# Reciprocal roots of the rows, spread to all partitions through rows in HBM in place of products on TensorE

## The chip, the cores and the metric

The kernel runs on all 8 cores of one Trainium2 chip. Every core works alone on its own 256 of the 2048 tokens; nothing is exchanged between cores. The metric is the device time in microseconds (us) of the slowest core. The kernel before takes 594.41 us (median of 3 runs, 594.39 to 594.86).

A core has TensorE (PE, its weight loads shown apart as PEld), VectorE (DVE), ScalarE (ACT), GpSimd (POOL) and SyncE (SP). Each runs its own instructions in order, and they wait for each other through semaphores. Here SP issues every DMA, in the order of its program: a wait on SP holds back all transfers that stand behind it.

## The reference, cut to what matters

One transformer layer: a differential attention beside a pooling branch, a cross attention to 256 memory rows, and an MLP. The change touches two places where a normalised row is needed with the tokens along the free dimension.

```python
def _rmsnorm(x, g):
    y = xf * lax.rsqrt(jnp.mean(xf * xf, axis=-1, keepdims=True) + EPS)
    return (y * g.astype(jnp.float32)).astype(x.dtype)

h = _rmsnorm(x, norm_mix_pre[l])
proj = h @ w_in[l]
q, k, v = ...                       # columns 0 to 1535 of proj, rope on q and k
u = proj[..., 3 * ATTN_WIDTH:]
o_attn = ...                        # causal differential attention, rmsnorm per head
o_pool = _multiscale_pool(u, pool_w[l], pool_scale[l])   # means over 2, 4, 8, 16 tokens
x = x + _rmsnorm(jnp.concatenate([o_attn, o_pool], axis=-1) @ w_out[l], norm_mix_post[l])
h = _rmsnorm(x, norm_cross_pre[l])
m = _rmsnorm(mem, norm_mem[l])
ckv = m @ w_ckv[l]                  # keys and values of the cross attention
...                                 # cross attention, then relu(h @ w_up)**2 @ w_down
```

## The kernel before, in words

**Tiles and precision.** The tokens are the keys of all 16 tiles of 128 rows, and the core's own 2 tiles of 128 queries, each with 16 rows of halo for the pooling windows (`OWN` = 2 x 144 = 288). Every operand of a product is held as a high and a low part in the format fp32r; `product` (lines 156 to 158) issues three matmuls for one. ACT writes the high part, DVE the low part.

**The norm.** x is multiplied with the weights unnormalised, and the result is scaled by 1/rms of its token afterwards. ACT squares a row tile (`row_square`, `square`, L662) and accumulates it into a column of `mean_sq`; POOL adds eps and raises it to the power -1/2 (`inverse_rms`, L595 and L598). The result stands in a column of `rstd`: one number per partition, the token being the partition. For q, k and v that is the form that is needed.

**Where another form is needed.** Two products have the tokens along the free dimension, and need the numbers along a row, the same row in all partitions. First `u`, the input of the pooling, computed channels by tokens (`pool_input`, stage t = 4) and scaled on DVE by `own_rstd_b` (`u_scale`, L1085, stage t = 5). Second the memory `mem_raw`, loaded transposed and normalised in place on DVE by `mem_rstd_b` (`m_norm`, L1167, 8 instructions in the tail of the key stages).

**How the row is made before.** DVE multiplies the identity by the column of `rstd` (`diagonal`, L1119): three diagonals for the core's own rows, after the rotation of q in stage t = 3, and two for the memory. PE multiplies a matrix of ones with each diagonal (L1508 to L1510 at the end of `pool_input`; L1625 ahead of `keys(TILES - 1)`), which puts the row into PSUM in all partitions, in bank 7 and in bank 6. ACT copies it to SBUF (L819, L858). Semaphores: `diag_done`, `spread_mm`, `spread_copied`.

**The order of the work.** It is written out by hand. PE goes through stages t = 0 to 12 (`keys(t)`, transposition of the rotated keys, `vals(t)`, with q in stage 2, the pooling input in stage 4, the pooling product in stage 7, and from stage 8 on the attention of the first query tile in between), then a tail with the last three key tiles, the attention of the second query tile, cross attention and MLP. The transposition of the last rotated keys, `k_transpose(TILES - 1)`, comes in the tail after half of `vals(TILES - 3)`.

**SP's queue around the change.** In its prologue: the last quarter of the input weights (`w_load(W_U)`, L464, 4 DMAs), then the four vectors of lambda and `subln_gain` (L526, L527), then the loop over t = 4 to 15 with the transposed tile (`tile_load`, L468), the row tile (`row_load`, L489, one buffer: it waits for the square of the tile before), and the two rope tables (`table_load`, L481 and L482). After the loop the transposed memory (L544) and the stream of weights.

Of the kernel before, what the change touches and what calls it, by code (L numbers as in the profile page):

```python
# [16 lines left out]
F32 = mybir.dt.float32  # L17
# [165 lines left out]
def build(nc, a, out):  # L183
    with ExitStack() as stack:
# [12 lines left out]
        def place(name, region, at, *shape, dtype=F32):  # L197

            return shaped(nc.alloc_sbuf_tensor_at(name, [P, int(np.prod(shape))], dtype, offset=region + 4 * at)[:, :], shape)
# [33 lines left out]
        diag = place("diag", SIDE, 11776, 3, P)  # L233
# [17 lines left out]
        mem_diag = place("mem_diag", VALUES, 7936, 2, P)  # L251
# [97 lines left out]
        diag_done, spread_mm, spread_copied = sem("diag_done"), sem("spread_mm"), sem("spread_copied")  # L349
# [47 lines left out]
        SPREAD_BANK = 7  # L397
# [57 lines left out]
        with nc.Block() as block:  # L455

            @block.sync
            def _(sp):
# [65 lines left out]
                w_load(W_U)  # L524
                for n, name in enumerate(("lambda_q1", "lambda_k1", "lambda_q2", "lambda_k2")):
                    sp.dma_start(lam_in[:, n], a[name].partition_broadcast(P)).then_inc(lam_in_done, 16)  # L526
                sp.dma_start(sub_gain[:], a["subln_gain"].partition_broadcast(P)).then_inc(lam_in_done, 16)  # L527
                for t in range(4, TILES):
                    if t > 4:
                        tile_load(t)  # L530
                    row_load(("key", t))
                    table_load(t)
                    if t == U_AFTER + 2:
                        sp.wait_ge(u_mm, 1)
                        sp.dma_start(pw_raw, a["pool_w"].rearrange("g p n -> p g n")).then_inc(pool_in, 16)
                        sp.dma_start(inv_count, a["inv_count"].partition_broadcast(P).rearrange(
                            "p (g r n) -> p g r n", g=GROUPS, n=P)).then_inc(pool_in, 16)
                        sp.dma_start(mask, a["mask"]).then_inc(mask_in, 16)
                    if ("mem", t - MEM_AFTER) in STAT:
                        row_load(("mem", t - MEM_AFTER))  # L540

                sp.wait_ge(x_lo_done, 2 * TILES)
# [99 lines left out]
            def _(act):  # L642
# [152 lines left out]
                for t in range(TAIL):  # L795
# [21 lines left out]
                    if t == U_AFTER + 1:  # L817
                        act.wait_ge(spread_mm, 1)
                        act.activation(own_rstd_b, ps[:, SPREAD_BANK, :OWN], ACT.Copy).then_inc(spread_copied, 1)  # L819
                        act.wait_ge(small_in, 16 * 7)  # L820
# [36 lines left out]
                act.wait_ge(spread_mm, 2)  # L857
                act.activation(mem_rstd_b, ps[:, AT_BANK, :MEM], ACT.Copy).then_inc(spread_copied, 1)  # L858
# [158 lines left out]
            def _(dve):  # L1017
# [63 lines left out]
                def u_scale():  # L1081
                    dve.wait_ge(u_mm, 1)
                    dve.wait_ge(spread_copied, 1)
                    for g in range(GROUPS):
                        done = dve.tensor_tensor(u_a[:, g].rearrange("p r n -> p (r n)"), ps[:, U_BANK[g], :OWN],  # L1085
                                                 own_rstd_b, ALU.mult)
                    done.then_inc(u_scaled, 1)
# [28 lines left out]

                def diagonal(target, stat, rows=P):
                    dve.wait_ge(rstd_done, stat + 1)
                    dve.tensor_scalar(target, ident[:rows, :rows], rstd[:rows, stat:stat + 1], None, ALU.mult  # L1119
                                      ).then_inc(diag_done, 1)  # L1120
# [89 lines left out]
                for t in range(TAIL):  # L1210
# [4 lines left out]
                    if t == Q_AFTER + 1:  # L1215
# [4 lines left out]
                        diagonal(diag[:, 0], STAT["own", 0])  # L1220
                        diagonal(diag[:, 1], STAT["own", 1])
                        diagonal(diag[:2 * HALO, 2, :2 * HALO], STAT["own", 2], 2 * HALO)
# [56 lines left out]
                for n in range(MT):  # L1279
                    diagonal(mem_diag[:, n], STAT["mem", n])  # L1280
# [3 lines left out]
                dve.wait_ge(spread_copied, 2)  # L1284
# [176 lines left out]
            def _(pe):  # L1461
# [33 lines left out]
                def pool_input():  # L1495
# [9 lines left out]
                    pe.wait_ge(const_done, 3)  # L1505
                    pe.wait_ge(diag_done, 3)
                    for r in range(2):
                        pe.matmul(ps[:, SPREAD_BANK, r * SPAN:r * SPAN + HALO], ones[:2 * HALO],  # L1508
                                  diag[:2 * HALO, 2, r * HALO:(r + 1) * HALO], start=True, stop=True)
                        last = pe.matmul(ps[:, SPREAD_BANK, r * SPAN + HALO:(r + 1) * SPAN], ones[:], diag[:, r], start=True,  # L1510
                                         stop=True)
                    last.then_inc(spread_mm, 1)
# [61 lines left out]
                for _ in range(WARM_UP):  # L1574
                    pe.matmul(ps[:, SPREAD_BANK, :P], ones[:], ones[:], start=True, stop=True)

# [45 lines left out]
                pe.wait_ge(diag_done, 3 + MT)  # L1622
                pe.wait_ge(aT_copied, A_STEPS)
                for n in range(MT):
                    last = pe.matmul(ps[:, AT_BANK, n * P:(n + 1) * P], ones[:], mem_diag[:, n], start=True, stop=True)  # L1625
                last.then_inc(spread_mm, 1)
# [7 lines left out]
                pe.wait_ge(spread_copied, 2)  # L1634
# [310 lines left out]
```

## Time and profile before

| what | value |
|---|---|
| median of 3 runs | 594.41 us (594.39 to 594.86) |
| profiled execution: its time / span of the slowest core | 593.24 us / 591.5 us |
| spans of the 8 cores | 589.4 to 591.5 us |
| mean granted TensorE clock of the cores | 0.995 to 0.999 of full speed |
| PE, DVE, ACT, POOL busy | 98%, 64%, 52%, 6% of the span |
| PE's share of the chain that ended last | 95% |

The profile covers one execution on the slowest core. Its span runs from the first to the last instruction; the execution's time is 1.7 us longer. "Busy" of an engine is the time in which it worked on any instruction. The chain is followed back from the last instruction, at each step to what released it; its pieces add up to the span, so a piece shows what an instruction cost the path, not how long it ran. A matmul's duration overlaps with the next one's. SPq in a timeline is SP's queue: there the duration is that of issuing a DMA, not of the transfer.

### The profile page before, as it was taken

The numbers are of one execution on the slowest core, as the hardware profiler recorded it, in microseconds if no ns is written. First come the engines' busy times: TensorE is split into PE (matmuls) and PEld (weight loads), VectorE is DVE, ScalarE is ACT, GpSimd is POOL, SyncE is SP. The second block draws the span as 40 slices with busy tenths as digits, with TensorE's granted clock in tenths as the row PEclk, the third lists the DMA queues.
The fourth block names the chain that finished last, engine by engine and source line by source line (L and its number), as shares of the span: only waits on it lengthen the run. The fifth ranks groups of instructions, "written<-read, shape, count | busy, mean of one in ns | idle before, by whom it ended". The sixth has DMA issues, their size and how long they took to land.

```text
span 591.5 us, 8251 instructions; the slowest of 8 cores (589.4 to 591.5 us)
## 1 busy us (share of the span) xinstructions
PE 582.3 (98%) x3268; PEld 507.9 (86%) x3268; DVE 380.6 (64%) x554; ACT 309.3 (52%) x507; POOL 36.2 (6%) x83
## 2 busy tenths in 40 slices
PE   8999999999999999999999999999999999999996
PEld 7888898888788888899988999988888888888884
DVE  4775953845656578687865866656775755655634
ACT  5676741453565435767664755545645535435322
POOL 0004010001010100000002010000000000000001
PEclk9899999999999999999999999999999999999999
DMA  7998326222323242123558494552566465465301
GB/s 229 334 298 243 108 75 145 96 76 77 106 87 106 76 148 71 65 80 142 175 196 271 144 284 143 137 183 72 177 247 218 142 220 208 142 227 200 143 0 72
DMA packets 28534, 91.12 MB, mean 154 GB/s; under 512 B 7984, under 2 KB 9008, under 8 KB 21712
## 3 DMA queue, kind: packets, MB, share of 16 engines
q1 hardware_dynamic: 28496, 90.60, 46.5%
q8 instruction: 26, 0.43, 0.3%
q14 instruction: 12, 0.10, 0.0%
HBM read 89.54 MB, written 1.05 MB: 153 GB/s over the span
## 4 chain that ended last, share of the span: by engine, by line
PE 95%; DMA 1%; DVE 1%; SPq 1%; ACT 0%; issue 0%; DVEq 0%; POOLq 0%; POOL 0%; ACTq 0%
PE banks L156 23%; PE banks L158 23%; PE banks L157 23%; PE banks L1835 9%; PE banks L1837 5%; PE banks L1559 4%; PE banks L1549 2%; PE banks L1539 2%; PE banks L1540 2%; DMA keys_raw<-in_w_in 1%; PE banks L1516 1%; PE banks L1694 1%; PE banks L1779 0%; SPq L473 0%; SPq L476 0%
## 5 line engine op out<-in xcount | busy, mean ns | idle before, releaser
L1300 DVE TENSOR_TENSOR ring_lo<-raws,ring_hi 128x2048 fp32r<-128x2048 f32 x52 | 117.6, 2288 | 33.5 <-ACT ring_hi L776 33.5
L156 PE MATMUL banks<-w_lo,x_hi 128*128 128x512 f32 x256 | 101.9, 398 | 1.9 <-DVE w_lo L1021 1.9
L158 PE MATMUL banks<-w_hi,x_lo 128*128 128x512 f32 x256 | 100.6, 393 | 0.0
L776 ACT ACTIVATE ring_hi<-raws 128x2048 fp32r<-128x2048 f32 x52 | 98.0, 1915 | 5.1 <-DMA raws<-in_stream 2.9
L157 PE MATMUL banks<-w_hi,x_hi 128*128 128x512 f32 x256 | 100.3, 392 | 0.0
L1835 PE MATMUL banks<-hT,ring_hi 128*128 128x512 f32 x240 | 60.0, 391 | 0.0
L156 PEld LDWEIGHTS banks<-w_lo,x_hi 128*128 128x128 f32 x256 | 48.6, 190 | 11.9 <-issue 2.2
L158 PEld LDWEIGHTS banks<-w_hi,x_lo 128*128 128x128 f32 x256 | 48.3, 189 | 10.3
L157 PEld LDWEIGHTS banks<-w_hi,x_hi 128*128 128x128 f32 x256 | 48.6, 190 | 9.7
L1835 PEld LDWEIGHTS banks<-hT,ring_hi 128*128 128x128 f32 x240 | 44.0, 188 | 8.4
L156 PE MATMUL banks<-ring_lo,act_hi 128*128 128x512 f32 x128 | 50.0, 391 | 0.0
L157 PE MATMUL banks<-ring_hi,act_hi 128*128 128x512 f32 x128 | 50.0, 390 | 0.0
L158 PE MATMUL banks<-ring_hi,act_lo 128*128 128x512 f32 x128 | 49.8, 389 | 0.0
L1001 ACT ACTIVATE up_part<-banks 128x512 f32<-128x512 f32 x15 | 8.9, 597 | 62.1 <-PE banks L1837 62.1
L1033 DVE TENSOR_TENSOR x_lo<-x_raw,x_hi 128x512 fp32r<-128x512 f32 x32 | 20.8, 686 | 27.0 <-ACT x_hi L671 26.9
L698 ACT ACTIVATE kst<-banks 64x512 fp32r<-64x512 f32 x32 | 18.9, 591 | 36.1 <-PE banks L1516 35.9
L1837 PEld LDWEIGHTS banks<-hT,ring_lo 128*128 128x128 f32 x240 | 32.7, 190 | 2.4
L1837 PE MATMUL banks<-hT,ring_lo 128*128 128x256 f32 x240 | 33.5, 282 | 0.0
L1443 DVE TENSOR_TENSOR up_sum<-banks,up_part 128x512 f32<-128x512 f32 x15 | 10.4, 690 | 33.8 <-ACT up_part L1001 33.8
L158 PEld LDWEIGHTS banks<-ring_hi,act_lo 128*128 128x128 f32 x128 | 24.0, 188 | 5.1
L156 PEld LDWEIGHTS banks<-ring_lo,act_hi 128*128 128x128 f32 x128 | 24.1, 188 | 4.6
L157 PEld LDWEIGHTS banks<-ring_hi,act_hi 128*128 128x128 f32 x128 | 24.1, 188 | 4.4
(225 smaller groups left out, 1204.4 us busy)
## 6 DMA issues: line engine op xcount, KB each, us to landing
raws<-in_stream SPq DMA_DIRECT2D x52, 1024.0 KB, 6.6
x_row<-in_x SPq DMA_DIRECT2D x16, 512.0 KB, 5.8
x_raw<-in_xT SPq DMA_DIRECT2D x14, 512.0 KB, 5.0
keys_raw<-in_w_in SPq DMA_DIRECT2D x12, 512.0 KB, 9.0
keys_raw<-in_w_in SPq DMA_DIRECT2D x8, 256.0 KB, 7.2
own_raw<-in_own_xT SPq DMA_DIRECT2D x4, 288.0 KB, 12.3
x_raw<-in_xT SPq DMA_DIRECT2D x4, 256.0 KB, 4.9
own_rows<-in_own_x SPq DMA_DIRECT2D x1, 1024.0 KB, 9.4
```

Of the source, the lines that this page charges most:

```text
L156: pe.matmul(out, w_hi, x_lo, start=start, stop=False)
L157: pe.matmul(out, w_hi, x_hi, start=False, stop=False)
L158: return pe.matmul(out, w_lo, x_hi, start=False, stop=stop)
L698: done = act.activation(kst[part, c:COMPS:2, t], by_block(ps[part, 2]), ACT.Copy)
L776: act.activation(ring_hi[ring_slot(j)], raws[raw_slot(j)], ACT.Copy).then_inc(ring_hi_done, 1)
L1033: dve.tensor_tensor(x_lo[x_buffer(t)][:, ks], raw_rows(t)[:, ks], f32(x_hi[x_buffer(t)][:, ks]), ALU.subtract).then_inc(x_lo_done, 1)
L1300: dve.tensor_tensor(ring_lo[ring_slot(j)], raws[raw_slot(j)], f32(ring_hi[ring_slot(j)]), ALU.subtract).then_inc(ring_lo_done, 1)
L1539: pe.matmul(ps[:, bank], q1[r][:, c, h], keys, start=True, stop=False)
L1540: pe.matmul(ps[:, bank], q2[r][:, c, h], keys, start=False, stop=True).then_inc(scores_mm, 1)
L1559: last = pe.matmul(block_, aT(step)[:, j], v_all[:, 4 * n + j, h * VD:(h + 1) * VD], start=(n == 0 and j == 0), stop=(n == CHUNKS[r] - 1 a ...
L1835: pe.matmul(up_banks(n)[:, i], hi[:, k, cols], hT[:, k], start=(k == 0), stop=False)
L1837: last = pe.matmul(up_banks(n)[:, i, :TOK], lo[:, k, cols], hT_hi[:, k], start=False, stop=(k == KD - 1))
```

## The change

The numbers go from the column of `rstd` to a row in HBM by DMA, and from there to all partitions by a second DMA that repeats the row. The diagonals on DVE, the matmuls with ones on PE, the copies on ACT and their semaphores are gone. SP gets the DMAs: four short ones for the own rows and one that reads them back, in the prologue around the loads of lambda; two for the memory's rows in stage t = 12 and one that reads them back after the loop. `u_scale` and `m_norm` wait for the landing of the second DMA.

```diff
-        diag = place("diag", SIDE, 11776, 3, P)
-        mem_diag = place("mem_diag", VALUES, 7936, 2, P)
+        own_rstd_row = nc.dram_tensor("own_rstd_row", (OWN,), F32, kind="Internal").ap()
+        mem_rstd_row = nc.dram_tensor("mem_rstd_row", (MEM,), F32, kind="Internal").ap()
@@ SP, prologue
                 w_load(W_U)
+                sp.wait_ge(rstd_done, STAT["own", 2] + 1)
+                for r in range(2):
+                    stat, halo = STAT["own", r], STAT["own", 2]
+                    sp.dma_start(own_rstd_row[r * SPAN:r * SPAN + HALO], rstd[r * HALO:(r + 1) * HALO, halo:halo + 1]
+                                 ).then_inc(own_row_out, 16)
+                    sp.dma_start(own_rstd_row[r * SPAN + HALO:(r + 1) * SPAN], rstd[:, stat:stat + 1]).then_inc(own_row_out, 16)
                 for n, name in enumerate(("lambda_q1", "lambda_k1", "lambda_q2", "lambda_k2")):
                     sp.dma_start(lam_in[:, n], a[name].partition_broadcast(P)).then_inc(lam_in_done, 16)
                 sp.dma_start(sub_gain[:], a["subln_gain"].partition_broadcast(P)).then_inc(lam_in_done, 16)
+                sp.wait_ge(own_row_out, 64)
+                sp.dma_start(own_rstd_b, own_rstd_row.partition_broadcast(P)).then_inc(own_rstd_in, 16)
                 for t in range(4, TILES):
...
+                    if t == TAIL - 1:
+                        sp.wait_ge(rstd_done, STAT["mem", MT - 1] + 1)
+                        for n in range(MT):
+                            stat = STAT["mem", n]
+                            sp.dma_start(mem_rstd_row[n * P:(n + 1) * P], rstd[:, stat:stat + 1]).then_inc(mem_row_out, 16)
+
+                sp.wait_ge(mem_row_out, 16 * MT)
+                sp.dma_start(mem_rstd_b, mem_rstd_row.partition_broadcast(P)).then_inc(mem_rstd_in, 16)
                 sp.wait_ge(x_lo_done, 2 * TILES)
@@ ACT
-                        act.wait_ge(spread_mm, 1)
-                        act.activation(own_rstd_b, ps[:, SPREAD_BANK, :OWN], ACT.Copy).then_inc(spread_copied, 1)
...
-                act.wait_ge(spread_mm, 2)
-                act.activation(mem_rstd_b, ps[:, AT_BANK, :MEM], ACT.Copy).then_inc(spread_copied, 1)
@@ DVE
-                    dve.wait_ge(spread_copied, 1)
+                    dve.wait_ge(own_rstd_in, 16)
...
-                        diagonal(diag[:, 0], STAT["own", 0])
-                        diagonal(diag[:, 1], STAT["own", 1])
-                        diagonal(diag[:2 * HALO, 2, :2 * HALO], STAT["own", 2], 2 * HALO)
...
-                for n in range(MT):
-                    diagonal(mem_diag[:, n], STAT["mem", n])
...
-                dve.wait_ge(spread_copied, 2)
+                dve.wait_ge(mem_rstd_in, 16)
@@ PE
-                    pe.wait_ge(const_done, 3)
-                    pe.wait_ge(diag_done, 3)
-                    for r in range(2):
-                        pe.matmul(ps[:, SPREAD_BANK, r * SPAN:r * SPAN + HALO], ones[:2 * HALO],
-                                  diag[:2 * HALO, 2, r * HALO:(r + 1) * HALO], start=True, stop=True)
-                        last = pe.matmul(ps[:, SPREAD_BANK, r * SPAN + HALO:(r + 1) * SPAN], ones[:], diag[:, r], start=True,
-                                         stop=True)
-                    last.then_inc(spread_mm, 1)
...
-                pe.wait_ge(diag_done, 3 + MT)
                 pe.wait_ge(aT_copied, A_STEPS)
-                for n in range(MT):
-                    last = pe.matmul(ps[:, AT_BANK, n * P:(n + 1) * P], ones[:], mem_diag[:, n], start=True, stop=True)
-                last.then_inc(spread_mm, 1)
...
-                pe.wait_ge(spread_copied, 2)
```

Two places of the programs show the move. A row is an instruction with its line, its output and its inputs. First PE between `pool_input` of stage 4 and `keys(5)`: the rows that both programs have stand without a sign, those of before alone with a minus.

```order
 L157 MATMUL banks<-own_hi,w_hi_7_80 128x288
 L158 MATMUL banks<-own_hi,w_lo_7_112 128x288
-L1508 MATMUL banks<-diag,ones 128x16
-L1510 MATMUL banks<-diag,ones 128x128
-L1508 MATMUL banks<-diag,ones 128x16
-L1510 MATMUL banks<-diag,ones 128x128
 L156 MATMUL banks<-w_lo_0_81,x_hi_123 128x512
 L157 MATMUL banks<-w_hi_0_49,x_hi_123 128x512
```

The last product of the pooling input is now followed at once by the first of `keys(5)`.

Second SP, from the last weights of the prologue to the next transposed tile, with what each row waits for. Before:

```order
L464 DMA keys_raw<-in_w_in 128x2x512 x3
L526 DMA lam_in<-in_lambda_q 128x64
L526 DMA lam_in<-in_lambda_k 128x64
L527 DMA sub_gain<-in_subln_gain 128x128
L489 DMA x_row<-in_x 128x1024 [waits ms_done]
L481 DMA tables<-in_rope_cos 128x64 [waits rope_done]
L482 DMA tables<-in_rope_sin 128x64
L468 DMA x_raw<-in_xT 128x2x512 [waits x_lo_done]
```

And now, where the numbers of lines are those of the changed kernel:

```order
L465 DMA keys_raw<-in_w_in 128x2x512 x3
L529 DMA own_rstd_row<-rstd 16x1 [waits rstd_done]
L531 DMA own_rstd_row<-rstd 128x1
L533 DMA lam_in<-in_lambda_q 128x64
L533 DMA lam_in<-in_lambda_k 128x64
L534 DMA sub_gain<-in_subln_gain 128x128
L536 DMA own_rstd_b<-own_rstd_row 128x288 [waits own_row_out]
L490 DMA x_row<-in_x 128x1024 [waits ms_done]
L482 DMA tables<-in_rope_cos 128x64 [waits rope_done]
L483 DMA tables<-in_rope_sin 128x64
L469 DMA x_raw<-in_xT 128x2x512 [waits x_lo_done]
```

The pairs of rows for the lambda vectors and for `own_rstd_row` each stand once here and are issued twice. The row tile of stage 4 (`x_row`) and all behind it now come after two waits, one for POOL and one for the landing of the four short writes.

## Rows read from the trace of the kernel before

**Rows 1.** The page: busy time, share of the span and instructions of each engine.
```profile
PE 582.3 (98%) x3268; PEld 507.9 (86%) x3268; DVE 380.6 (64%) x554; ACT 309.3 (52%) x507; POOL 36.2 (6%) x83
```

**Rows 2.** The page: the chain that ended last, by engine.
```profile
PE 95%; DMA 1%; DVE 1%; SPq 1%; ACT 0%; issue 0%; DVEq 0%; POOLq 0%; POOL 0%; ACTq 0%
```

**Rows 3.** Waits of PE: us in total, times, longest.
```profile
PE banks L156 <- DVE w_lo L1021: 1.9, 1, 1.9
...
PE banks L1549 <- DVE keys_raw L1157: 0.5, 1, 0.5
```

**Rows 4.** The chain at the end of `pool_input`: start us, us, what.
```profile
92.57 0.32 PE banks L1508 x2
92.89 0.42 PE banks L1510 x2
93.31 0.32 PE banks L1508 x2
93.63 0.42 PE banks L1510 x2
```

**Rows 5.** The chain ahead of `keys(TILES - 1)`.
```profile
216.99 0.45 PE banks L1625 x4
```

**Rows 6.** Stretch 90 to 105 us: PE, PEld, DVE, ACT, POOL busy, PEclk, DMA share, GB/s.
```profile
90.00:105.00 15.00, 15.00 (x79) 12.73 (x78) 6.83 (x12) 1.60 (x3) 0.00 (x0) 1.00 0.69 163
```

**Rows 7.** Timeline of DVE: start us, us, instruction, idle before and its end.
```profile
75.19 1.28 DVE L1033 TENSOR_TENSOR x_lo<-x_raw,x_hi 128x512 fp32r<-128x512 f32 x2
...
94.60 1.55 DVE L1085 TENSOR_TENSOR u_a<-banks,own_rstd_b 128x288 f32<-128x288 f32 x4 [11.00 <-ACT own_rstd_b L819]
```

**Rows 8.** Timeline of SP's queue, 48 to 63 us: start us, issuing time, DMA.
```profile
48.95 0.71 SPq L526 DMA_DIRECT2D lam_in<-in_lambda_q  x1
...
51.81 0.43 SPq L489 DMA_DIRECT2D x_row<-in_x  x1
...
62.54 0.38 SPq L468 DMA_DIRECT2D x_raw<-in_xT  x1
```

**Rows 9.** Timeline of POOL: the root of the halo rows.
```profile
49.78 0.54 POOL L598 TENSOR_TENSOR rstd<-mean_eps,minus_half 32x1 f32<-32x1 f32 x1
```

**Rows 10.** Timeline of ACT, 67 to 70 us: square of stage 4's rows, copy of v.
```profile
67.39 1.04 ACT L662 ACTIVATE x_row<-x_row 128x1024 f32<-128x1024 f32 x1
...
68.55 0.69 ACT L730 ACTIVATE v_all<-banks,rstd 128x512 f32<-128x512 f32 x1
```

**Rows 11.** The chain: PE's transposition ahead of `vals(4)`, and that of the last keys.
```profile
73.95 0.44 PE banks L1516 x4
...
227.49 0.44 PE banks L1516 x4
```

**Rows 12.** DMA issues: KB each, median us from issue to landing.
```profile
sub_gain<-in_subln_gain SPq DMA_DIRECT2D x1, 64.0 KB, 9.9
```

**Rows 13.** Landing times of `x_row`, 18 DMAs of 512 KB.
```profile
DMA to landing us min/median/max: 3.4/5.6/13.0
```

**Rows 14.** Landing times of the rope tables, 32 DMAs of 32 KB.
```profile
DMA to landing us min/median/max: 1.6/3.3/11.8
```

**Rows 15.** The page, DMA queue: packets, MB, share of 16 engines.
```profile
q1 hardware_dynamic: 28496, 90.60, 46.5%
```

**Rows 16.** Timeline of SP's queue, 181 to 214 us.
```profile
181.35 0.43 SPq L482 DMA_DIRECT2D tables<-in_rope_sin  x1
...
192.53 0.38 SPq L468 DMA_DIRECT2D x_raw<-in_xT  x1
...
211.13 0.43 SPq L482 DMA_DIRECT2D tables<-in_rope_sin  x1
...
213.50 0.33 SPq L544 DMA_DIRECT2D mem_raw<-in_memT  x1
```

**Rows 17.** Timeline of DVE, 219 to 226 us.
```profile
219.55 3.26 DVE L1167 SCALAR_TENSOR_TENSOR mem_raw<-mem_raw,gain_mem,mem_rstd_b 128x256 f32<-128x256 f32 x8 [0.17 <-DMA mem_raw<-in_memT]
222.96 0.75 DVE L1049 SCALAR_TENSOR_TENSOR rotated<-banks,rstd,tables 128x512 f32<-128x512 f32 x1
...
224.53 0.69 DVE L1061 TENSOR_TENSOR rotated<-rotated,rope_b 128x512 f32<-128x512 f32 x1
```

More of the change, by code:

```diff
@@ L348, in build @@
         q_mm, u_mm, k_mm, v_mm = sem("q_mm"), sem("u_mm"), sem("k_mm"), sem("v_mm")
-        diag_done, spread_mm, spread_copied = sem("diag_done"), sem("spread_mm"), sem("spread_copied")
+        own_row_out, own_rstd_in = sem("own_row_out"), sem("own_rstd_in")
+        mem_row_out, mem_rstd_in = sem("mem_row_out"), sem("mem_rstd_in")
         rope_step, rope_done = sem("rope_step"), sem("rope_done")
@@ L396, in build @@
         Q_BANK = (6, 7)
-        SPREAD_BANK = 7
+        WARM_BANK = 7
         def k_bank(t):
@@ L1115, in pool_means @@
                     done.then_inc(pooled_step, 1)
[L1117 to L1120, printed above, removed]
                 def row_max(row, ns=None):
@@ L1574, in _ @@
                 for _ in range(WARM_UP):
-                    pe.matmul(ps[:, SPREAD_BANK, :P], ones[:], ones[:], start=True, stop=True)
+                    pe.matmul(ps[:, WARM_BANK, :P], ones[:], ones[:], start=True, stop=True)
                 for k in range(KD):
```

## The prediction

> **What bounds the kernel now.** I read the shares of busy time first, then the chain that ended last, then PE's waits, and only then the neighbourhood of the edited lines. PE is busy 98% of the span, the next engine 64% [rows 1], and PE holds 95% of the chain [rows 2]. In the whole span PE waits for another engine twice worth the name, 1.9 us in the first weights and 0.5 us in the attention [rows 3]. So the kernel is a row of matmuls: what leaves PE's program leaves the time, unless its going uncovers a wait. What leaves ACT or DVE is worth nothing by itself.
>
> **PE, own rows.** Four matmuls of the program, each executed as two instructions, go from the end of `pool_input`. In the chain they are 0.32 + 0.42 + 0.32 + 0.42 = 1.48 us [rows 4], from 92.57 to 94.05. PE is granted its full clock there (2.4 GHz, 1.00 [rows 6]), so this is their price at the speed at which the rest runs too. The next in PE's program is `keys(5)`, which needs the low part of tile 5: done at 75.19 + 1.28 = 76.47 [rows 7], 16 us before 92.57. Nothing is late there, so the 1.48 us is a true gain on PE.
>
> **PE, memory rows.** Two matmuls, as four instructions: 0.45 us [rows 5]. Behind them stands `keys(15)`. It needs the low part of tile 15, which is what SP awaits ahead of the memory's load, issued at 213.50 [rows 16]: so that was done 3.5 us before 216.99. Sum on PE: 1.48 + 0.45 = 1.93 us.
>
> **ACT and DVE.** The two copies on ACT and the five diagonals on DVE cost nothing now and give nothing back, as both engines wait for PE around them; in `u_scale` DVE waits 11.00 us [rows 7], first for PE's product, then for the matmuls and the copy. Now it may start near 92.7 in place of 94.60, 1.9 us sooner. PE's next needs of DVE move forward by 1.5 us, so DVE's reserve there is no smaller. I count 0.
>
> **SP, own rows.** This is where the change can cost. SP would now reach the new wait where it issued the lambda vectors, at 48.95 [rows 8]. POOL finishes the last root at 49.78 + 0.54 = 50.32 [rows 9], so SP stands 1.4 us. Then nine issues (four short writes, five old loads) at some 0.5 us each, the lambda loads' own rate (from 48.95 to 51.81 for five and their gaps, 0.57 each [rows 8]): writes issued by about 52.6, the rest by 55.5. Then SP stands until the four writes have landed; call that time T. The queue was full just then: the load of `sub_gain`, issued amid the same traffic, took 9.9 us [rows 12]. No write of a column to HBM is in this trace, so I bound it by landings: from 1.6 us, the shortest of a table [rows 14], to 13.0, the longest of a row tile [rows 13]. I take 9, near `sub_gain`, since the same weights stand ahead in the queue: T = 61.6; by the two ends T = 55.5 (SP is not free before) and 65.6.
>
> Behind SP's wait stand: the read-back `own_rstd_b`, the row tile of stage 4 (issued at 51.81 before), two tables, then the transposed tile 5 (62.54 [rows 8]). At T = 61.6 the row tile goes out near 62.2 and lands 5.6 us later [rows 13], at 67.8, where ACT wants it at 67.39 [rows 10]: ACT is late by 0.4 us. That is covered: behind the square ACT has the copy of v, finished at 68.55 + 0.69 = 69.24 [rows 10], for which PE asks only at 73.95 + 0.44 = 74.39 [rows 11]. So there are 5.15 us of cover, and the row tile may land until 67.39 + 5.15 = 72.5, which puts the point at T = 72.5 - 5.6 - 0.6 = 66.3. Even the far end, 65.6, stays under it. The transposed tile 5 slips from 62.54 to some 63.6, and is first used by ACT after the split of the next weights, behind 69.24. Cost 0. The read-back lands by T + 0.6 + 13.0 at the worst, 79.2, and DVE asks at 92.57: 13 us of cover.
>
> Here a rule of the Trainium skill differs from the row. The page "DMA: Bandwidth & Descriptors" (section Anatomy of one DMA) gives a transfer a fixed cost of about 2.0 us whatever its size, most of it the receipt of the write, longest where the target is HBM. By it alone the writes would have landed before SP is free at 55.5, and by the row T is 61.6; the sum is the same, only the reserve ahead of 66.3 differs.
>
> **SP, memory rows.** The two writes go out behind the tables of stage 12, issued until 181.78, and SP was then idle until 192.53 [rows 16]: 10.7 us for two issues of half a microsecond. The read-back leaves after the last table, 211.13 + 0.43 = 211.56; the writes have had 29 us. With the own rows' gain of 1.48 the read-back leaves at 210.1, and the memory's load behind it waits for tile 15, 213.50 - 1.48 = 212.0, so the new issue delays it by nothing. DVE's `m_norm` began at 219.55, when the memory landed [rows 17]; that becomes 218.1. The row must land within 218.1 - 210.1 = 8.0 us to stay hidden; the median of a table is 3.3 and the longest 11.8 [rows 14]. Then 3.26 us of `m_norm`, and DVE starts the last rotation at 218.1 + 3.4 = 221.5, ends it at 221.5 + (224.53 + 0.69 - 222.96) = 223.8, and PE asks for it at 227.49 [rows 11] - 1.93 = 225.56. 1.8 us of cover remain. Cost 0.
>
> **Sum.** 593.24 (the profiled execution; its span is 591.5) - 1.93 = 591.3. This execution lay 1.2 us under the median of the runs, 594.41, so against the median the forecast is 594.41 - 1.93 = 592.5 us, a gain of 0.32%.
>
> **Rivals.**
>
> A, slower: SP held too long by the four writes. They are 288 packets of 4 bytes. The mean packet of this trace keeps an engine for 0.465 x 16 x 591.5 / 28496 = 0.154 us [rows 15]; 18 packets on each of 16 engines are then 2.8 us beyond their place in the queue. That is for packets of 3 KB. Were a 4-byte write to HBM four times as dear, 11 us come on top of 9: T = 52.6 + 20 = 72.6, 6.3 us behind the point of 66.3. The copy of v is late by that, PE stands in `vals(4)`, and the time is 594.41 + 6.3 - 1.9 = 598.8. It decides from T = 66.3 on, and makes the kernel slower than before by 0.2% from T = 69.4 on. Against it: nothing near such a landing is in the trace. For it speaks a rule of the Trainium skill, "DMA: Bandwidth & Descriptors", Specifications: a transfer of less than 512 B makes the DMA engine read, modify and write. No row here shows such a write.
>
> B, no change: the memory's read-back comes late. At the longest landing of a table, 11.8 us, it is there at 221.9 and not 218.1; the last rotation ends 3.8 us later, at 227.6, PE waits 2.0 us, and the 1.93 is gone: 594.5. It decides from a landing of 9.8 us on. Against it: nothing but tables and a row tile of some microseconds before is in that queue.
>
> C, part of the gain given back: PE comes 1.5 to 1.9 us sooner to every later wait, and where DVE or ACT were just in time with work not started by PE, some of it is lost. Two places run close: the 0.5 us wait [rows 3], and the last rotation above. In both DVE's chain starts from a matmul, so it moves along with PE. If half of it is lost: 593.5, a gain of 0.16%.
>
> D, the loss of the memory matmuls is swallowed by a wait behind them and only 1.48 counts: 592.9, still faster.
>
> **How the numbers follow.** Forecast and D together 0.70 (faster by 0.20 to 0.36%); A 0.07, of which nearly all slower; B 0.06; C 0.12. The remaining 0.05 is for a change of layout that the profile does not show, to either side. A measurement of this kernel can tell about 0.2%, 1.2 us, from no change (the runs before spread over 0.5 us). Faster 0.71, same 0.21, slower 0.08. The likeliest case's own range is 591.6 to 593.3 (the sum, and half a microsecond to a microsecond of scatter between executions). To hold 8 in 10 it reaches over C and B but not to A: 591.3 to 594.6.
>
> **What would show it.** In the profile after: no PE rows at the end of `pool_input`, `keys(5)` directly behind, near 92.6; `u_scale` near 92.7, released by PE; no new wait of PE in the list of its waits. The four writes land before 66, and the row tile of stage 4 goes out near 62 instead of 51.81. The last `k_transpose` starts near 225.6. I am wrong if PE shows a wait in `vals(4)` (A), if DVE's `m_norm` is released by the read-back and not by the memory (B), or if PE's later stages are not 1.9 us earlier with none of these (C).

## The result and the profile after

The changed kernel takes 617.12 us (median of 3 runs) against 594.63 us before: a ratio of 1.0376, 95% interval 1.0352 to 1.0400. The forecast was 592.5 us. In some executions of any kernel here a part of the chip runs at a lower clock (a fourth one of the changed kernel, at 629.9 us); ratios and times leave such executions out, and where the profiled one was such (e6_late) the rows are from the undisturbed half.

The page of the changed kernel, with the answers to [rows 1] and [rows 2]:

```profile
span 615.3 us, 8225 instructions; the slowest of 8 cores (602.4 to 615.3 us)
PE 585.0 (95%) x3256; PEld 508.2 (83%) x3256; DVE 380.0 (62%) x549; ACT 308.1 (50%) x505; POOL 35.0 (6%) x83
...
PE 80%; DMA 11%; DVE 4%; SPq 2%; ACT 2%; issue 1%; POOL 0%; DVEq 0%; POOLq 0%; ACTq 0%
PE banks L156 19%; PE banks L157 19%; PE banks L158 19%; PE banks L1825 9%; DMA x_row<-in_x 5%; PE banks L1827 5%; DMA own_rstd_row<-rstd 4%; PE banks L1554 3%; DMA keys_raw<-in_w_in 2%; PE banks L1544 2%; PE banks L1534 2%; PE banks L1535 
```

(SP's queue is SPq. "PE banks L156" is a matmul of line 156 that writes to PSUM.) PE is still the chain's largest part, but DMA went from 1% to 11%, and two transfers are named: the short write of the own rows and a row tile. Line numbers are those of the changed kernel, some lines off those of before. PE's waits on the slowest core, against [rows 3]:

```profile
PE banks L156 <- ACT v_all L747: 12.7, 1, 12.7
PE banks L1554 <- ACT keys_raw L723: 5.3, 1, 5.3
PE banks L1544 <- DVE keys_raw L1165: 1.8, 2, 1.3
```

The first stands in `vals(4)`, where PE asks for the copy of v that the prediction gave 5.15 us of cover; the second and third in the attention of stage 12. Over the 8 cores PE waits 13.7 to 24.6 us in all, before 2.3 to 3.6.

**The first stall.** SP's queue from the last old load of the prologue on (compare [rows 8]), and under it what SP waited for:

```profile
57.35 0.48 SPq L534 DMA_DIRECT2D sub_gain<-in_subln_gain  x1
76.51 0.33 SPq L536 DMA_DIRECT2D own_rstd_b<-own_rstd_row  x1
76.88 0.43 SPq L490 DMA_DIRECT2D x_row<-in_x  x1
```

```profile
SPq L536 <- DMA own_rstd_row<-rstd: 18.7, 1, 18.7
```

The chain of the same stretch (start us, us, what) shows the write on the path from its issue to SP's release, then the row tile, then the copy of v:

```profile
54.55 21.94 DMA own_rstd_row<-rstd
...
76.88 9.05 DMA x_row<-in_x
...
87.13 0.70 ACT v_all L747
```

So the prediction's T is 76.5 on this core and not 61.6, and the row tile goes out 25.1 us later than the 51.81 of before. ACT (compare [rows 10]) squares the tile at 85.95 in place of 67.39:

```profile
85.95 1.06 ACT L679 ACTIVATE x_row<-x_row 128x1024 f32<-128x1024 f32 x1 [17.68 <-DMA x_row<-in_x]
```

This is not the whole of it. T is 63.5 to 76.6 over the 8 cores, and PE's wait in `vals(4)` does not follow it: it is 10.2 to 15.3 us everywhere. Core 7 has the earliest T, 63.5, inside the prediction's bounds and before the point of 66.3. All four of its writes had landed, its row tile was issued at once, and still took 19.7 us to land (17.1 and 18.1 us on cores 4 and 2, with T = 65.5 and 67.3; 7.1 to 10.1 us on the five cores with T from 71.0 on). Core 7's SP and ACT, and two stretches of it, where the engines for DMA moved 4 and 3 GB/s with the tile outstanding:

```profile
63.50 0.33 SPq L536 DMA_DIRECT2D own_rstd_b<-own_rstd_row  x1
63.87 0.43 SPq L490 DMA_DIRECT2D x_row<-in_x  x1
...
83.63 1.06 ACT L679 ACTIVATE x_row<-x_row 128x1024 f32<-128x1024 f32 x1 [17.99 <-DMA x_row<-in_x]
```

```profile
70.00:74.00 4.00, 2.52 (x14) 1.88 (x12) 0.00 (x0) 0.00 (x0) 0.00 (x0) 1.00 1.00 4
74.00:78.00 4.00, 0.00 (x0) 0.00 (x0) 0.00 (x0) 0.00 (x0) 0.00 (x0) 0.70 0.50 3
```

There PE stood 13.0 us, though SP's wait was over in time. What a core loses is the speed of its loads, for a time that does not end with the landing of its own writes. Other cores' writes were still out then (T = 76.6 on core 6), if the cores started together; times are counted from each core's own start.

**The second stall.** At stage 12 nobody waits for the two writes of the memory's rows. SP's queue there, and ACT's square of the row tile, on core 5:

```profile
190.53 0.33 SPq L490 DMA_DIRECT2D x_row<-in_x  x1
...
191.85 0.90 SPq L555 DMA_DIRECT2D mem_rstd_row<-rstd  x2
```

```profile
202.82 1.06 ACT L679 ACTIVATE x_row<-x_row 128x1024 f32<-128x1024 f32 x1 [11.28 <-DMA x_row<-in_x]
```

The tile needed 12.3 us, though it was issued 1.3 us ahead of the writes; before, the row tile of this stage took 3.6 to 4.9 us on the 8 cores. ACT stands 11.28 us, and PE 5.3 + 1.8 us in the attention behind it, 0.5 of which it also stood before. On the other cores the row tile ahead of the writes mostly landed in time (3.2 to 3.4 us on six, 11.3 on core 2), and the two tiles behind them took 11.3 to 20.1 us.

**The clock.** Each stall costs a second time. Stretches of the same core (PE, PEld, DVE, ACT, POOL busy, then PEclk, DMA share, GB/s; before: [rows 6]):

```profile
84.00:88.00 4.00, 0.13 (x1) 0.14 (x1) 0.00 (x0) 2.02 (x4) 0.74 (x2) 0.50 0.70 261
88.00:92.00 4.00, 4.00 (x10) 3.13 (x11) 3.54 (x6) 4.00 (x8) 0.00 (x0) 0.50 0.50 152
92.00:96.00 4.00, 4.00 (x18) 3.26 (x17) 3.97 (x7) 3.87 (x8) 0.78 (x2) 0.87 0.00 0
...
208.00:212.00 4.00, 2.91 (x9) 2.52 (x10) 1.84 (x4) 0.60 (x1) 0.00 (x0) 0.50 0.69 192
```

While PE stood, the granted clock fell from 1.00 (2.4 GHz) to 0.50 (1.2 GHz), and PE came back at that: 10 matmuls in 4 us at 88, against 18 in the next 4 us. Busy time multiplied by what is missing of the clock is an estimate of the loss: 2.0 + 0.5 us after the first stall and some 2.3 us after the second (1.5 of it in the row shown), about 5 us in all. The sum for this core, 5, whose span was 589.7 us before: + 22.3 us of waits (24.6 - 2.3), + 5 of clock, - 1.9 of matmuls = + 25.4, measured + 25.6.

**What did go as planned.** DVE's `u_scale`, against [rows 7], is released by PE's product and no longer by ACT, and the first matmul of `keys(5)` starts 0.13 us after the last of `pool_input`:

```profile
108.44 0.29 PE L158 MATMUL banks<-own_hi,w_lo 128*128 128x288 f32 x1
108.57 0.39 PE L156 MATMUL banks<-w_lo,x_hi 128*128 128x512 f32 x1
...
108.77 1.55 DVE L1098 TENSOR_TENSOR u_a<-banks,own_rstd_b 128x288 f32<-128x288 f32 x4 [7.88 <-PE banks L158]
```

### The profile page after: what moved, and what is told of

It is laid out like the page before. It is cut to its first block, busy times and chain, and to the rows that moved or that the text cites. A ratio compares the mean times of both kernels' runs of the same rounds, so it can differ in the third digit from the quotient of the medians.

```text
span 615.3 us, 8225 instructions; the slowest of 8 cores (602.4 to 615.3 us)
## 1 busy us (share of the span) xinstructions
PE 585.0 (95%) x3256; PEld 508.2 (83%) x3256; DVE 380.0 (62%) x549; ACT 308.1 (50%) x505; POOL 35.0 (6%) x83
## 4 chain that ended last, share of the span: by engine, by line
PE 80%; DMA 11%; DVE 4%; SPq 2%; ACT 2%; issue 1%; POOL 0%; DVEq 0%; POOLq 0%; ACTq 0%
PE banks L156 19%; PE banks L157 19%; PE banks L158 19%; PE banks L1825 9%; DMA x_row<-in_x 5%; PE banks L1827 5%; DMA own_rstd_row<-rstd 4%; PE banks L1554 3%; DMA keys_raw<-in_w_in 2%; PE banks L1544 2%; PE banks L1534 2%; PE banks L1535 2%; DVE w_lo L1034 1%; SPq L465 1%; PE banks L1511 1%
## 5 line engine op out<-in xcount | busy, mean ns | idle before, releaser
L156 PE MATMUL banks<-w_lo,x_hi 128*128 128x512 f32 x256 | 102.7, 401 | 14.1 <-ACT v_all L747 12.7
L156 PEld LDWEIGHTS banks<-w_lo,x_hi 128*128 128x128 f32 x256 | 48.9, 191 | 25.6 <-ACT v_all L747 12.9
L158 PEld LDWEIGHTS banks<-w_hi,x_lo 128*128 128x128 f32 x256 | 48.8, 190 | 10.6
L156 PE MATMUL banks<-ring_lo,act_hi 128*128 128x512 f32 x128 | 50.0, 391 | 0.0
L715 ACT ACTIVATE kst<-banks 64x512 fp32r<-64x512 f32 x32 | 18.9, 591 | 40.9 <-PE banks L1511 40.7
L679 ACT ACTIVATE x_row<-x_row 128x1024 f32<-128x1024 f32 x18 | 19.0, 1054 | 37.6 <-DMA x_row<-in_x 37.4
L1034 DVE SCALAR_TENSOR_TENSOR w_lo<-keys_raw,gain_mix_pre,w_hi 128x512 fp32r<-128x512 f32 x32 | 22.3, 747 | 23.6 <-ACT w_hi L670 23.4
## 6 DMA issues: line engine op xcount, KB each, us to landing
own_raw<-in_own_xT SPq DMA_DIRECT2D x4, 288.0 KB, 12.9
```

Source lines behind the costliest of these rows:

```text
L156: pe.matmul(out, w_hi, x_lo, start=start, stop=False)
L158: return pe.matmul(out, w_lo, x_hi, start=False, stop=stop)
L679: act.activation(junk, source, ACT.Square, scale=D ** -0.5, accum_out=mean_sq[:rows, n:n + 1]).then_inc(ms_done, 1)
L715: done = act.activation(kst[part, c:COMPS:2, t], by_block(ps[part, 2]), ACT.Copy)
L1034: dve.scalar_tensor_tensor(w_lo[what][k], w_raw[what][:, k], gain_mix_pre[:, k:k + 1], f32(w_hi[what][k]), ALU.mult, ALU.subtract).then_in ...
```

## The experiments

In all of them but e2_mem, e8_sbuf and e11_mem64 only the own rows go through HBM, and the memory's rows are spread by products as before. In e2_mem and e11_mem64 only the memory's rows go through HBM, in e8_sbuf both.

### One half at a time

e1_own: the memory's part undone.

> The changed kernel with the memory's rows put back as products (diagonals, two matmuls, copy on ACT), so that only the own rows go through HBM. Theory H (the landing of the four short writes holds SP, and the row tile of stage 4 is late): SP's wait stays near 19 us and PE's wait in vals(4) near 12.7 us, the time is 594.6 + 12.7 - 5 to + 3 for the clock lost after the stall, some 605 to 610. Rival G (the loss is spread over the whole kernel, by HBM or the clock): the time stays above 613.

Measured 608.1 and 616.2 us in two runs, a ratio of 1.030 with a wide interval, 1.0003 to 1.0596; the profiled one (608.1) has these waits of PE and of SP on its slowest core, and these landings of the row's transfers (min, median, max):

```profile
PE banks L156 <- ACT v_all L739: 12.3, 1, 12.3
```

```profile
SPq L536 <- DMA own_rstd_row<-rstd: 19.9, 1, 19.9
```

```profile
DMA to landing us min/median/max: 6.0/18.8/23.8
```

In this profile the first stall alone is there, on every core (9.3 to 12.4 us in `vals(4)`), so G, a loss spread over the whole kernel, falls. The time of H, 605 to 610, holds for this execution and not for the other, which left no trace: there one core took 614.3 us and the other seven 601.9 to 606.4.

e2_mem: the own part undone.

> The other half: only the memory's rows go through HBM, the own rows are products again. Theory H2 (the two short writes of stage 12 stand in the same queue as the tile loads and hold them up though nobody waits for the writes): row tiles around them land in over 10 us in place of 5, PE waits 4 to 7 us in the attention, the time is 599 to 605. Rival (that stall is only an echo of the first one): PE has no new wait, and the time is 594.2, 0.45 us under before.

Measured 604.3 us, a single execution. ACT and PE on the slowest core, 5, and SP's queue:

```profile
ACT x_row L671 <- DMA x_row<-in_x: 10.9, 1, 10.9
```

```profile
PE banks L1564 <- ACT keys_raw L715: 5.0, 1, 5.0
```

```profile
177.03 0.33 SPq L490 DMA_DIRECT2D x_row<-in_x  x1
...
178.35 0.90 SPq L547 DMA_DIRECT2D mem_rstd_row<-rstd  x2
```

The second stall needs no first one. The writes took 12.9 and 16.5 us (8.1 to 17.6 at the slowest on the 8 cores), and the row tile ahead of them 11.9 (the 13.8 us that the expectations of e7_behind and e11_mem64 name for it are of another row tile). On the other seven cores the tile ahead landed in 3.2 to 4.1 us; it was the two tiles behind the writes that took long, 11.5 to 21.0 us. H2 holds: a write that nobody waits for holds up the loads beside it. Here too the loads stay slow when the core's own writes have landed: on core 4 both had by 184.6, and the row tile issued at 179.37 came at 195.7. Only core 4 had no new wait of PE worth the name; core 5's was the longest.

The two halves cost some 13.5 and 9.7 us against 594.6, the median of before beside them, and the whole change 22.5.

### What makes the write slow

e3_512 writes as many packets, of 512 bytes; e4_spread and e5_64 keep 4 bytes but put them 512 and 64 bytes apart; e9_s2 and e10_s4 put them 8 and 16 bytes apart. All read the row back from an input vector, behind the landing of the writes, so u is not normalised there. The edits, in `own_wide`, a tensor of (OWN, W) in HBM:

```diff
-sp.dma_start(own_rstd_row[r * SPAN + HALO:(r + 1) * SPAN], rstd[:, stat:stat + 1])
+sp.dma_start(own_wide[r * SPAN + HALO:(r + 1) * SPAN], ones[:])                          # e3: W = 128
+sp.dma_start(own_wide[r * SPAN + HALO:(r + 1) * SPAN, :1], rstd[:, stat:stat + 1], ...)  # e4: 128, e5: 16, e10: 4, e9: 2
-sp.dma_start(own_rstd_b, own_rstd_row.partition_broadcast(P))
+sp.dma_start(own_rstd_b, a["norm_mlp_post"][:OWN].partition_broadcast(P))
```

> As e1_own, but each of the 288 packets written to HBM has 512 bytes (a row of ones) and not 4; the row is then read back from an input vector of the same length, so u is not normalised. Waits and places are as in e1_own. Theory S (a write of few bytes is what is slow): the writes land in about 10 us as the loads around them do, SP is free near 62, PE has no wait in vals(4), and the time is about 593. Rival N (the number of packets is slow, or HBM's receipt as such): writes land in about 20 us, time as e1_own.

> As e1_own, but each 4-byte packet goes to a place of its own, 512 bytes from the next, in place of 288 neighbours in 1152 bytes; the row is read back from an input vector of the same length, so u is not normalised. Theory L (neighbours in one line of memory wait for each other, as each is a read, a change and a write of the same line): writes land in about 10 us, and the time is about 593. Rival S (each 4-byte write is slow wherever it goes): landing about 20 us and time as e1_own.

> As e4_spread, with the 4-byte packets 64 bytes apart in place of 512 (u again not normalised). Theory L64 (packets that change the same 64 bytes of memory wait for each other): as e4_spread, writes land in 7 to 9 us, time about 593. Rival L512 (the stretch that has to be apart is larger than 64 bytes): landing between 9 and 24 us, with a wait of SP of 5 to 20 us.

> As e5_64 (own rows alone, read-back from an input vector, u not normalised), with the 4-byte packets 8 bytes apart: 8 packets in each 64 bytes, against 16 in e1_own and 1 in e5_64. Theory L (packets that change the same 64 bytes go one after the other): the landing behind the loads of the queue falls about in half, from some 19 us in e1_own to 12 to 15, SP waits 8 to 12 us. Rival (any sharing costs the whole): landing and time as e1_own.

> The same with the packets 16 bytes apart, 4 in each 64 bytes. Theory L: the landing is 8 to 11 us, of which 7 to 8 are the queue's loads ahead, SP waits 5 to 7 us, PE has no wait in vals(4), time about 593. Rival: as e1_own.

What was measured, over the 8 cores of each profiled execution:

| kernel | bytes of a packet, apart | packets in 64 bytes | longest landing, us | SP's wait, us | PE's wait in `vals(4)`, us | time, us |
|---|---|---|---|---|---|---|
| e1_own | 4, 4 | 16 | 23.8 | up to 19.9 | 9.3 to 12.4 | 608.1 |
| e9_s2 | 4, 8 | 8 | 13.2 | 4.4 to 9.6 | 0 to 4.7 | 598.1 |
| e10_s4 | 4, 16 | 4 | 9.3 | 2.1 to 5.6 | 0 to 0.8 | 592.2 |
| e5_64 | 4, 64 | 1 | 9.3 | 2.5 to 5.4 | none | 593.1 |
| e4_spread | 4, 512 | 1 | 8.8 | 2.3 to 5.3 | none | 594.1 |
| e3_512 | 512, 512 | - | 8.9 | 3.3 to 5.3 | none | 593.9 |

The column "packets in 64 bytes" is worked out from the distances. The times are of single executions, those of before beside them 592.3 to 596.4; the ratios of e5_64, e4_spread and e3_512, from more executions, are 0.9994, 0.9991 and 0.9975. The row of landings of one core, of e9_s2, e10_s4 and e5_64 in this order (core 6 in each):

```profile
DMA to landing us min/median/max: 11.2/11.7/13.2
```

```profile
DMA to landing us min/median/max: 8.8/8.9/9.2
```

```profile
DMA to landing us min/median/max: 8.2/8.4/9.3
```

The number of packets is the same in all six, the size is 4 bytes in five. What separates 24 us from 9 is how close together in HBM the packets are: 4 and 8 bytes apart they cost, 16, 64 and 512 bytes apart they do not show above the 8 to 9 us that packets of 512 bytes take in this queue too. S and N fall, and L512 falls: more than 64 bytes of distance brings nothing. The expected proportion is not met: over 9 us the excess is some 15, 4 and 0 us with 16, 8 and 4 packets in 64 bytes, and in e9_s2 SP waits 4.4 to 9.6 us where 8 to 12 were expected (2.1 to 5.6 in e10_s4, where 5 to 7 were). Of L there stays that closeness costs.

That the packets collide because they change the same stretch is an inference, and the size of the stretch is not shown. One of 64 bytes needs a second rule, as 4 packets in it cost nothing; one of 16 bytes (4, 2, 1, 1 and 1 packets) needs none. The distances also change how much HBM the packets cover in all, 1152 bytes at 4 apart and 4608 at 16 apart, and no run holds that fixed.

The Trainium skill ("DMA: Bandwidth & Descriptors", Specifications) says that under 512 B the engine reads, modifies and writes. No price of size shows here: 4-byte packets 64 bytes apart land as soon as those of 512 bytes, at 9.3 and 8.9 us. Whether the engine reads first, no run here can tell.

e12_one tries whether packets that one of the DMA engines writes collide as well: the column as 127 + 1 elements. The trace does not name the engine of a packet, so that one engine wrote the 127 stays an assumption.

```diff
+sp.dma_start(own_line[r, :P - 1], rstd[:P - 1, stat:stat + 1]).then_inc(own_row_out, 16)
+sp.dma_start(own_line[r, P - 1:], rstd[P - 1:, stat:stat + 1]).then_inc(own_row_out, 16)
```

> Own rows alone, u not normalised. The two columns of 128 are written as 127 + 1 elements side by side, so that one DMA engine may carry nearly all of a column; the halo's 32 packets go 64 bytes apart. Theory B (packets of different engines collide in a line, those of one engine do not): the landing is 8 to 14 us, queue included. Theory C (each packet of a line waits for the one before, whoever sends it; some 19 us for 16 packets is 0.7 to 1.2 us each): 127 packets in a row take 90 to 150 us and the time is above 660.

Neither came out. The time is 615.1 us (one execution), and SP's queue on its slowest core is held in the issue itself, so the landing is no longer measured alone:

```profile
52.35 0.69 SPq L532 DMA_DIRECT2D own_line<-rstd  x1
53.08 6.35 SPq L533 DMA_DIRECT2D own_line<-rstd  x1
...
60.22 6.80 SPq L533 DMA_DIRECT2D own_line<-rstd  x1
...
84.24 0.33 SPq L538 DMA_DIRECT2D own_rstd_b<-in_norm_mlp_post  x1
```

From 52.35 to 84.24 there are 31.9 us for 254 packets beside the loads, 0.13 us each at the most: C's 0.7 to 1.2 us for each is refuted, but B's 8 to 14 us is missed too. No run wrote 127 packets in this way and far apart, so the 31.9 us can be the price of so many packets behind each other as well as that of collisions. What two neighbouring packets do to each other in detail stays open.

### Is it SP's wait, or the queue?

e6_late leaves the writes and moves the wait and the read-back behind the loads of stage 5.

```diff
-                sp.wait_ge(own_row_out, 64)
-                sp.dma_start(own_rstd_b, own_rstd_row.partition_broadcast(P)).then_inc(own_rstd_in, 16)
                 for t in range(4, TILES):
...
                     table_load(t)
+                    if t == U_AFTER + 1:
+                        sp.wait_ge(own_row_out, 64)
+                        sp.dma_start(own_rstd_b, own_rstd_row.partition_broadcast(P)).then_inc(own_rstd_in, 16)
```

> As e1_own (own rows alone through HBM, 4-byte packets side by side, writes in the same place), but SP waits for them and reads them back only behind the loads of stage 5, so that the row tile of stage 4 is issued at once again. Theory W (SP's wait is what costs): the row tile lands in time, PE has no wait in vals(4), time about 593. Rival Q (the writes choke the queue whoever waits): the row tile, issued near 57, stands behind the writes, lands past 73, and PE still waits about 5 to 10 us in vals(4); time 600 to 606.

Measured 608.7 us, a single execution. SP's issue of the row tile, ACT's square of it and PE's wait on core 5:

```profile
57.71 0.43 SPq L490 DMA_DIRECT2D x_row<-in_x  x1
```

```profile
80.89 1.06 ACT L672 ACTIVATE x_row<-x_row 128x1024 f32<-128x1024 f32 x1 [13.28 <-DMA x_row<-in_x]
```

```profile
PE banks L156 <- ACT v_all L740: 8.3, 1, 8.3
```

SP does not wait, the row tile is issued at 57.71, 19 us sooner than in the changed kernel, and takes 23.2 us. PE waits 6.9 to 10.6 us in `vals(4)` on cores 4 to 7. Q holds in its mechanism, W falls: without SP's wait the tile is ready for ACT at 80.89, nearly as late as the 83.63 on core 7 of the changed kernel. The time lies over the 600 to 606 us that Q gave.

e7_behind also puts the writes behind the tile.

> As e6_late, with the writes behind the row tile and tables of stage 4 too. By theory Q the row tile then lands as before the change, the writes clog the queue from some 53 to 75 while only the tile of stage 5 stands behind them, which has reserve, and PE has no wait in vals(4): time 592.5 to 594. By theory W the same. If the writes disturb transfers issued ahead of them too (the row tile of stage 12 in e2_mem, issued 1.3 us before them, took 13.8 us): the row tile of stage 4 lands after 65 and the time is above 595.

Measured 602.2 us, ratio 1.0115 (1.0086 to 1.0144): better than e6_late, still slower than before. The 592.5 to 594 us that Q and W gave were missed; the third case of the expectation, that the writes disturb loads ahead of them, came out. SP's queue on the slowest core:

```profile
54.64 0.67 SPq L490 DMA_DIRECT2D x_row<-in_x  x1
...
56.49 1.55 SPq L538 DMA_DIRECT2D own_rstd_row<-rstd  x1
58.08 14.70 SPq L540 DMA_DIRECT2D own_rstd_row<-rstd  x1
```

and ACT's square of that tile:

```profile
79.59 1.06 ACT L673 ACTIVATE x_row<-x_row 128x1024 f32<-128x1024 f32 x1 [11.99 <-DMA x_row<-in_x]
```

The tile, issued 1.8 us before the first write, took 24.9 us, and SP itself hung 14.7 us in issuing one of the writes. Placing them late is no cure on three cores of eight (1, 3, 6: landings of 22.5 to 24.9 us, PE waits of 5.4 to 7.0; the others 9.7 to 18.9 us, before the change 8.4 to 13.2). Core 7 of the changed kernel and core 4 of e2_mem show that loads stay slow after their own core's writes have landed. So the writes of other cores, or an after-effect of the own ones, hold them; no run had the writes on one core alone, and the two were not told apart.

### The writes without their collisions

e11_mem64 is e2_mem with the packets 64 bytes apart (the row read back from an input vector, so the memory is not normalised).

> As e2_mem (memory's rows alone), with the 4-byte packets 64 bytes apart in HBM; the row is read back from an input vector of the same length, so the memory is not normalised. Theory L: the two writes land in 2.5 to 4 us, the row tile of stage 12 in 4 to 6 and no longer 13.8, PE has no wait in the attention beyond the 0.5 us of before, and the time is 0.45 us under before. Rival (two DMAs more in that queue disturb it by themselves): PE keeps a wait of some microseconds there, the time stays over 598.

Landings of the two writes on core 2 (2.3 to 4.3 us over the 8 cores), against 14.9 to 17.6 us at the longest on six cores of e2_mem and 8.1 and 9.5 on the other two:

```profile
DMA to landing us min/median/max: 3.6/3.9/4.2
```

PE has its 0.5 us wait of before and no other in that attention, and the tiles around the writes land in 3.2 to 5.5 us. The ratio is 0.9991 (0.9967 to 1.0015): the 0.45 us do not stand clear of scatter, the 10 us of e2_mem are gone.

e8_sbuf keeps the whole computation and both changes, and moves the 4-byte packets off HBM: they gather the column in one partition of SBUF, from there the row goes to HBM as one piece.

```diff
+        own_row = place("own_row", SIDE, 11776, OWN)
+        mem_row = place("mem_row", VALUES, 7936, MEM)
...
-                    sp.dma_start(own_rstd_row[r * SPAN + HALO:(r + 1) * SPAN], rstd[:, stat:stat + 1]).then_inc(own_row_out, 16)
+                    sp.dma_start(own_row[:1, r * SPAN + HALO:(r + 1) * SPAN], rstd[:, stat:stat + 1]).then_inc(own_row_in, 16)
...
+                    if t == 4:
+                        sp.wait_ge(own_row_in, 64)
+                        sp.dma_start(own_rstd_row, own_row[0]).then_inc(own_row_out, 16)
...
+                    if t == 5:
+                        sp.wait_ge(own_row_out, 16)
+                        sp.dma_start(own_rstd_b, own_rstd_row.partition_broadcast(P)).then_inc(own_rstd_in, 16)
```

> Both rows again, but the 4-byte packets gather the column in one partition of SBUF; from there the row goes to HBM as one piece and is read back to all partitions, each step waited for one stage later, so that SP hardly stands. Theory L (only packets to HBM that share a line are slow): the gathers land in about 8 us under load and 2 to 4 us else, PE loses both sets of matmuls and gains no wait: 1.9 us under before, ratio 0.997. Rival (packets of 4 bytes side by side are slow in SBUF too): gathers take 15 to 20 us, row tiles around them are late, and the time is above before.

Measured 592.9 us (median of 7 executions), before 594.4 (10); ratio 0.9966, interval 0.9950 to 0.9982. SP's waits on its slowest core, and the landings of the own and of the memory's gathers there:

```profile
SPq L548 <- DMA own_row<-rstd: 3.9, 1, 3.9
...
SPq L543 <- DMA own_rstd_row<-own_row: 0.4, 1, 0.4
```

```profile
DMA to landing us min/median/max: 8.6/8.9/9.5
```

```profile
DMA to landing us min/median/max: 2.7/3.2/3.6
```

4-byte packets side by side are as quick in SBUF (4.6 to 9.5 us for the own rows, 2.5 to 3.6 for the memory's over the 8 cores) as spread ones in HBM. This version is faster than the kernel before by about what the prediction had given the change, and 24 us faster than the changed kernel. Its waits also stand later in SP's program; that helps to hide the landings and does not explain that they are short.

## Why the prediction was wrong

It failed in two terms of the step on SP's own rows, and in the step on the memory's rows, which it put at nothing. Behind all three lies one thing that it left out: what packets side by side in HBM do to the loads.

- **T, the landing of the four writes.** The step "I take 9, near `sub_gain`", with 13.0 as far end, came from the landings of loads. Measured on the slowest core: up to 21.9 us, T = 76.5, 10 us behind the point of 66.3; over the cores 63.5 to 76.6. A load says what the queue ahead costs, and that part was right (up to 8.8 and 9.3 us in e4_spread and e5_64). What the write's own packets cost was missing, and no row of before had such a write. Nor does the 2.0 us of the Trainium skill ("DMA: Bandwidth & Descriptors", Anatomy of one DMA) fit here: the page measured it for DMAs that GpSimd issues, SP issues these, and the shortest spread write took 2.3 us (e11_mem64).
- **The row tile, "lands 5.6 us later".** This term would have sunk the forecast even with T right: on core 7 T was 63.5, inside the bounds, and the tile took 19.7 us, 13.0 of which PE stood. In e5_64, where the packets stand apart, the tile took 6.7 to 10.1 us and nobody stood. The 5.6 was the median of a whole kernel, somewhat short for this place (8.4 to 13.2 before), but that error alone was covered.
- **Rival A had the place and the sign**, with a chance of 0.07: PE waits in `vals(4)`, behind the copy of v. Of the mechanism it had half. Its rule makes the cost grow with T from 66.3 on; e6_late takes SP's wait away and keeps the stall, and on core 7 T costs nothing by that rule. Its reason was off too: it made packets dear by their size, and they are dear by how close together they are (e3_512 to e10_s4). Its price, 4 us, was a fifth of the loss.
- **The memory's writes, counted at 0.** The step looked at SP: idle, issue hidden, landing not needed for 29 us. All true, and PE stood 0.8 to 7.1 us there on the 8 cores (0.5 before). What I did not ask is what those packets do to the loads beside them.
- **The clock** had no term, as no stall was forecast: about 5 us on the slowest core.
- **PE's gain of 1.93 us fits**: in e8_sbuf, where nothing is late, the kernel is 0.34% faster (interval 0.18 to 0.50%), and 0.32% was forecast. The medians shown for it give 0.26%, so D, 0.25%, is not excluded; C's 0.16% lies just outside the interval. B has no part in it: the memory's read-back landed in 3.1 us, and `m_norm` waited for the memory itself.
- **The range** left A out, because every landing known lay under A's point. The bound was drawn from transfers of another kind; for a thing that the trace does not have, the far end has to reach to where it decides.

## What to carry to other kernels

Price a DMA by its packets and by where they go, not only by its bytes and by who waits for it: on each core 288 packets of 4 bytes side by side in HBM cost this kernel some 13.5 us (e1_own), the same packets spread (e5_64) nothing that shows. A transfer that nobody waits for still stands among the others, and so may those of the other cores; list which loads are in flight beside it. A way that worked here to turn a column over the partitions into a row: gather it in SBUF and send the row to HBM in one piece.

## What the runs showed of the hardware

- 4-byte packets written to HBM, 288 on each of 8 cores: longest landing 23.8 us at 4 bytes apart, 13.2 at 8, 9.3 at 16 and at 64, 8.8 at 512, in a queue where packets of 512 bytes took 8.9 us. With 256 packets on each core and little else in the queue: up to 17.6 us side by side against 2.3 to 4.3 us at 64 bytes apart.
- Loads issued behind such writes took 11.5 to 21.0 us where they took 3.2 to 5.5 us beside spread ones (e2_mem, e11_mem64), also after the core's own writes had landed: 19.7 us on core 7 of the changed kernel, with 3 to 4 GB/s moved meanwhile. In e7_behind some issued ahead of the writes were held too (1.8 us ahead: 24.9 us; 3.3 us ahead, on core 6: 22.9 us), and issuing a DMA hung for 14.7 us.
- Gathered side by side in SBUF, packets of 4 bytes land in 2.5 to 3.6 us with little else in the queue (e8_sbuf).
- After PE had stood for 12.7 us, its first 4 us of work were granted half the clock, 0.50.
